# 32-row blocks substituted on GpSimd over four partitions each, one block-inverse level fewer, T from U by transposes

**Profiler page.** One profiled execution on the slowest core, in us unless ns is written; L12 is line 12 of the kernel. 1 busy time (PEld: TensorE's weight loads), 2 busy tenths in 40 slices (PEclk: granted clock), 3 DMA queues, 4 the chain that ended last, 5 costly groups with the idle time before them and its releaser, 6 DMA issues.

```text
span 696.8 us, 17753 instructions; the slowest of 8 cores (687.6 to 696.8 us)
## 1 busy us (share of the span) xinstructions
PE 666.9 (96%) x6873; PEld 477.5 (69%) x6873; DVE 458.2 (66%) x1140; ACT 329.5 (47%) x775; POOL 218.9 (31%) x473
## 2 busy tenths in 40 slices
PE   5989999999999998999999999999999999999893
PEld 3957944655676667867856677767796776898461
DVE  4899564889576634878366656787625766377754
ACT  5685343356447443583145433764214654554531
POOL 1440020656346125512511135442802621001011
PEclk9998899999999998999999999999999999999997
DMA  8754211243112103320021212201011231134002
GB/s 239 227 152 147 63 28 50 90 93 94 34 35 60 30 16 91 85 84 19 19 51 46 86 52 77 68 27 51 13 22 62 67 85 36 31 124 136 1 4 88
DMA packets 44355, 48.45 MB, mean 70 GB/s; under 512 B 27953, under 2 KB 31985, under 8 KB 44146
## 3 DMA queue, kind: packets, MB, share of 16 engines
q1 hardware_dynamic: 43840, 47.21, 24.1%
q10 hardware_dynamic: 434, 0.13, 0.1%
HBM read 40.21 MB, written 7.11 MB: 68 GB/s over the span
## 4 chain that ended last, share of the span: by engine, by line
PE 84%; DVE 5%; issue 2%; ACT 2%; DMA 1%; POOL 0%; SPq 0%; POOLq 0%; ACTq 0%; DVEq 0%
PE bank L818 50%; PE bank L1034 3%; PE bank L1059 3%; PE bank L1008 3%; PE bank L1090 2%; PE bank L959 2%; PE bank L979 2%; PE bank L1017 2%; PE bank L982 2%; PE bank L992 2%; PE bank L913 2%; PE bank L1046 2%; PE bank L924 2%; PE bank L831 2%; PE bank L963 1%
## 5 line engine op out<-in xcount | busy, mean ns | idle before, releaser
L818 PE MATMUL bank<-xTh,W 128*128 128x512 f16 (+3 forms) x944 | 282.9, 358 | 4.2 <-DVE xTl L1465 2.6
L818 PE MATMUL bank<-xTl,W 128*128 128x512 f16 (+3 forms) x472 | 167.6, 357 | 0.0
L818 PEld LDWEIGHTS bank<-xTh,W 128*128 128x128 f16 x944 | 92.6, 99 | 81.4 <-DVE xTl L1465 3.0
L818 PE MATMUL bank<-W,xTh 128*128 128x128 f16 x1280 | 114.7, 222 | 0.0
L818 PE MATMUL bank<-W,xTl 128*128 128x128 f16 x640 | 111.9, 221 | 0.0
L818 PEld LDWEIGHTS bank<-W,xTh 128*128 128x128 f16 x1280 | 101.2, 99 | 2.2 <-issue 0.8
L818 PEld LDWEIGHTS bank<-xTl,W 128*128 128x128 f16 x472 | 46.9, 99 | 27.5 <-issue 0.3
L818 PEld LDWEIGHTS bank<-W,xTl 128*128 128x128 f16 x640 | 63.5, 99 | 0.0
L1365 DVE SCALAR_TENSOR_TENSOR W<-wst,W 128x512 f16<-128x512 f32 x60 | 43.6, 755 | 26.0 <-ACT W L1097 26.0
L1782 POOL TENSOR_TENSOR A<-A,masks 128x512 f32<-128x512 f32 x16 | 21.1, 1324 | 95.0 <-DMA A<-g_scr 94.5
L1652 DVE CUSTOM_DVE_ANT_0 SC<-bank,keys 128x512 f32<-128x512 f32 (+2 forms) x64 | 38.8, 638 | 15.5 <-PE bank L1034 15.0
(11 more groups left out here) (222 smaller groups left out, 1313.3 us busy)
## 6 DMA issues: line engine op xcount, KB each, us to landing
wst<-in_w SPq DMA_DIRECT2D x30, 512.0 KB, 3.7
SC<-in_x SPq DMA_DIRECT2D x16, 512.0 KB, 5.6
A<-g_scr SPq DMA_DIRECT2D x16, 256.0 KB, 3.3
a_scr<-A SPq DMA_DIRECT2D x16, 256.0 KB, 2.0
wst<-in_w_out SPq DMA_DIRECT2D x4, 512.0 KB, 3.8
Cv<-in_w_out SPq DMA_DIRECT2D x4, 512.0 KB, 4.3
keys<-in_c_keys SPq DMA_DIRECT2D x1, 1024.0 KB, 10.0
A<-a_scr SPq DMA_DIRECT2D x64, 8.0 KB
```

The costliest lines, as they stand in the source:

```text
L818: mm = pe.matmul(dst, lhs, rhs, start=start, stop=stop)
```

**Starting point.**

- time, median of 3 runs: 699.56 us (696.34 to 701.39)
- profiled execution, its own time: 698.83 us
- its span, slowest core (3): 696.8 us; cores 687.6 to 696.8
- busy, PE / DVE / ACT / POOL: 96% / 66% / 47% / 31%
- PE busy in 0-100 us: 87.82 us, granted clock 0.93
- PE busy in 100-200, 200-300, 300-400 us: 98.45, 98.09, 99.55 us
- PE busy in 400-500, 500-600 us: 100.00, 100.00 us
- PE busy in 600-697 us: 83.03 us, granted clock 0.93
- POOL busy, whole span: 218.9 us, 473 instructions

**Task.**

```python
m = jnp.where(strict, jnp.einsum("bhncd,bhnsd->bhncs", k_beta, k) * decay, 0.0)
t_inv = lax.linalg.triangular_solve(eye + m, eye, left_side=True, lower=True)
u = t_inv @ v_beta
w = t_inv @ (k_beta * jnp.exp(g_cum)[..., None])
def step(state, xs):          # lax.scan over the chunks
    v_new = u_i - w_i @ state
    o_i = qd_i @ state + a_i @ v_new
    state = state * jnp.exp(gl_i) + kd_i.T @ v_new
```

**Change tried.** Blocks have 32 rows. A block lies on four partitions: each holds all of A's block and every fourth row of U, and GpSimd does 31 column steps of two operations on 128 partitions, in four parts that the order of its queue places one by one. A half (32 blocks) fills the buffer, so both halves use it in turn. Of each group's products only the diagonal 32x32 blocks are written to DRAM, in four transfers, and they are read four times. Only U comes back; `expand` lays out U, and a VectorE transpose of its 32x32 blocks (`turn`) makes T. `y` and `z2` have two levels, 32 and 64. AQ is gone (the product goes into E2), small buffers are merged, and the orders of all five engines are new.

```diff
@@ constants
-BB = 16
+BB = 32
 NB = P // BB
-LEVELS = 3
+LEVELS = 2
...
+SPLIT = 4
+SUB_PARTS = 4
 GH = NG // HALVES
-HB = P // HALVES
+HB = GH * GC * NB
...
-        "sub": steps("sub", heads_, range(HALVES)), "tput": steps("tput", heads_, range(HALVES)),
+        "sub": steps("sub", heads_, range(HALVES), range(SUB_PARTS)), "tput": steps("tput", heads_, range(HALVES)),
@@ the order of the queues, GpSimd's as the example (those of all five engines are new)
     "gpsimd": """
-        xq*16 gbm*3 e2 gbm gram*2 sub gram z0 expand*2 gram z1 sub gbm gram expand gbm gram pv oq sub gbm gram
-        expand e2 gbm gram expand sub pv gbm z1 expand s3*2 z0 oq gbm gram expand gram sub pv gbm gram expand e2 pv
-        z1 gbm expand gram sub expand gbm s3 oq e2 s3 z0 gbm expand gram*2 sub expand gbm gram gbm pv gram expand
-        sub s3 expand s3 pv z1 expand*2 pv z0 oq s3*2 pv
+        xq*16 gbm e2 gbm*3 gram*2 sub*2 gram sub z0 sub oq gram expand sub*4 z1 expand gbm expand gram gbm pv gram
+        gbm sub*3 gram sub expand*2 gbm gram gbm pv sub*4 gram expand e2 z1 s3*2 expand z0 gbm gram sub*4 gbm gram
+        expand pv gbm oq gram sub expand sub pv sub z1 sub expand s3 gbm*2 e2 oq gram s3 expand z0 gram gbm sub*2
+        expand gram sub*2 gbm pv expand gram sub s3 sub s3 e2 expand sub pv sub expand z1 expand pv oq z0 s3*2 pv
     """,
@@ buffers, SyncE: block out to DRAM, block in, substituted block out and in
-        A16 = sb("A16", [P, BB, BB])
-        T16 = sb("T16", [P, BB, BB])
-        U16 = sb("U16", [P, BB, BB])
-        prod16 = sb("prod16", [P, BB, BB])
-        TC = sb("TC", [P, 2, NT, BB])
+        A32 = sb("A32", [P, BB, BB])
+        U32 = sb("U32", [P, BB // SPLIT, BB])
+        prod32 = sb("prod32", [P, BB // SPLIT, BB])
+        UC = sb("UC", [P, NT, BB])
...
 
                     h, g = a
                     sp.wait_ge(a_ready, NG * h + g + 1)
-                    wait(sp, a16_in[g // GH], 16 * GC * GH * h)
-                    sp.dma_start(a_scr[g], A[:, GC * g:GC * (g + 1), :].rearrange("p c n -> p (c n)"))\
-                        .then_inc(a_out[g], 16)
+                    wait(sp, a32_in[g // GH], 16 * SPLIT * GH * h)
+                    for b in range(NB):
+                        rows = slice(BB * b, BB * (b + 1))
+                        dst = bass.AP(a_scr.tensor, a_scr.offset + (g * GC * NB + b) * BB * BB,
+                                      [[BB, BB], [NB * BB * BB, GC], [1, BB]])
+                        sp.dma_start(dst, A[rows, GC * g:GC * (g + 1), rows]).then_inc(a_out[g], 16)
                 elif kind == "gread":
                     h, g = a
-                    sp.wait_ge(a_out[g], 16 * (h + 1))
-                    wait(sp, sub_s, HALVES * (h - 1) + g // GH + 1)
-                    for c in range(GC):
-                        i = GC * g + c
-                        src = bass.AP(a_scr.tensor, a_scr.offset + g * P * GC * P + c * P,
-                                      [[BB * GC * P + BB, NB], [GC * P, BB], [1, BB]])
-                        sp.dma_start(A16[NB * i:NB * (i + 1), :, :], src).then_inc(a16_in[g // GH], 16)
+                    sp.wait_ge(a_out[g], 16 * NB * (h + 1))
+                    wait(sp, sub_s, HALVES * h + g // GH)
+                    src = a_scr[g].rearrange("(q i) -> q i", i=BB * BB)
+                    first = GC * NB * SPLIT * (g % GH)
+                    for s in range(SPLIT):
+                        dst = A32[first + s:first + GC * NB * SPLIT:SPLIT, :, :].rearrange("q i j -> q (i j)")
+                        sp.dma_start(dst, src).then_inc(a32_in[g // GH], 16)
                 elif kind == "tput":
                     h, half = a
 
-                    rows = slice(HB * half, HB * (half + 1))
                     sp.wait_ge(sub_s, HALVES * h + half + 1)
-                    wait(sp, tc_in[half], 32 * h)
-                    sp.dma_start(t_scr[0, rows], T16[rows, :, :].rearrange("p i j -> p (i j)")).then_inc(t_out[half], 16)
-                    sp.dma_start(t_scr[1, rows], U16[rows, :, :].rearrange("p i j -> p (i j)")).then_inc(t_out[half], 16)
+                    wait(sp, uc_in[half], 16 * h)
+                    for s in range(SPLIT):
+                        dst = bass.AP(t_scr.tensor, t_scr.offset + (half * HB * BB + s) * BB,
+                                      [[BB * BB, HB], [SPLIT * BB, BB // SPLIT], [1, BB]])
+                        sp.dma_start(dst, U32[s:P:SPLIT, :, :]).then_inc(u_out[half], 16)
                 elif kind == "tget":
                     h, half = a
-                    sp.wait_ge(t_out[half], 32 * (h + 1))
+                    sp.wait_ge(u_out[half], 16 * SPLIT * (h + 1))
 
                     if h:
                         sp.wait_ge(expanded, NG * (h - 1) + GH * (half + 1))
                     chunks = slice(GC * GH * half, GC * GH * (half + 1))
-                    for side in range(2):
-                        src = bass.AP(t_scr.tensor, t_scr.offset + (side * P + HB * half) * BB * BB,
-                                      [[BB, P], [NB * BB * BB, GC * GH], [1, BB]])
-                        sp.dma_start(TC[:, side, chunks, :], src).then_inc(tc_in[half], 16)
+                    src = bass.AP(t_scr.tensor, t_scr.offset + half * HB * BB * BB,
+                                  [[BB, P], [NB * BB * BB, GC * GH], [1, BB]])
+                    sp.dma_start(UC[:, chunks, :], src).then_inc(uc_in[half], 16)
@@ TensorE, z2
 
-                    wait(pe, tu, TUZ * gi + v)
+                    if v:
+                        pe.wait_ge(tu, TUZ * gi + v)
+                    else:
+                        pe.wait_ge(turned_t, gi + 1)
@@ VectorE
+                elif kind == "turn":
+                    h, g = a
+                    gi = NG * h + g
+                    dve.wait_ge(expanded, gi + 1)
+                    dve.transpose(TU[:, g % 2, 0, :, :].rearrange("p c n -> p (c n)"),
+                                  TU[:, g % 2, 1, :, :].rearrange("p c n -> p (c n)")).then_inc(turned_t, 1)
@@ GpSimd
 
-                    h, half = a
-                    pool.wait_ge(a16_in[half], 16 * GC * GH * (h + 1))
-                    wait(pool, t_out[half], 32 * h)
-                    n = 2 * BB * (HALVES * h + half)
-                    on = slice(HB * half, HB * (half + 1))
-
-                    pool.memset(fence[:], 0.0).then_inc(pool_done, 1)
-                    pool.wait_ge(pool_done, HALVES * h + half + 1)
-                    pool.tensor_copy(T16[on, :, :].rearrange("p i j -> p (i j)"), id16[on, :]).then_inc(sub_step, 1)
-                    for k in range(BB - 1):
-                        below, known = slice(k + 1, BB), slice(0, k + 1)
-                        shape = [HB, BB - 1 - k, k + 1]
+                    h, half, part = a
+                    m = HALVES * h + half
+                    n = (2 * BB - 1) * m
+                    if part == 0:
+                        pool.wait_ge(a32_in[half], 16 * SPLIT * GH * (h + 1))
+                        wait(pool, u_out[1 - half], 16 * SPLIT * (h + half))
+                        pool.tensor_copy(U32[:, :, :].rearrange("p i j -> p (i j)"), id32).then_inc(sub_step, 1)
+                    for k in range(part * BB // SUB_PARTS, min((part + 1) * BB // SUB_PARTS, BB - 1)):
+                        below, known = slice(k + 1, BB), slice(0, k // SPLIT + 1)
+                        shape = [P, k // SPLIT + 1, BB - 1 - k]
                         pool.wait_ge(sub_step, n + 2 * k + 1)
-                        pool.tensor_tensor(prod16[on, below, known], A16[on, below, k:k + 1].to_broadcast(shape),
-                                           T16[on, k:k + 1, known].to_broadcast(shape), ALU.mult).then_inc(sub_step, 1)
+                        pool.tensor_tensor(prod32[:, known, below], A32[:, None, below, k].to_broadcast(shape),
+                                           U32[:, known, k:k + 1].to_broadcast(shape), ALU.mult).then_inc(sub_step, 1)
                         pool.wait_ge(sub_step, n + 2 * k + 2)
-                        pool.tensor_tensor(T16[on, below, known], T16[on, below, known], prod16[on, below, known], ALU.add)\
+                        pool.tensor_tensor(U32[:, known, below], U32[:, known, below], prod32[:, known, below], ALU.add)\
                             .then_inc(sub_step, 1)
-                    pool.wait_ge(sub_step, n + 2 * BB - 1)
-                    pool.tensor_copy(U16[on, :, :], T16[on, :, :].rearrange("p k j -> p j k")).then_inc(sub_step, 1)
-                    pool.wait_ge(sub_step, n + 2 * BB)
-                    pool.sem_inc(sub_s, 1)
+                    if part == SUB_PARTS - 1:
+                        pool.wait_ge(sub_step, n + 2 * BB - 1)
+                        pool.sem_inc(sub_s, 1)
                 elif kind == "expand":
                     h, g = a
                     gi = NG * h + g
-                    pool.wait_ge(tc_in[g // GH], 32 * (h + 1))
+                    pool.wait_ge(uc_in[g // GH], 16 * (h + 1))
 
```

(103 more changed lines are left out.)

80 lines of the change are left out of this document (16 added, 64 removed).

**Effect.** Run time went up by 2.5%.

| | before | after |
|---|---|---|
| time, median | 697.95 us (4 runs, 694.94 to 701.39) | 716.42 us (716.36 in the profiled run) |
| span of the slowest core | 696.8 us | 714.7 us (core 5) |
| granted clock, median of each die | 0.984, 0.986 | 0.957, 0.955 |
| ratio of times | | 1.0252, 95% interval 1.0182 to 1.0322 |

The change makes the kernel slower by 2.5%.

A forecast was written before the change was run, and what follows sets the result against it. The prediction took TensorE to bound the kernel where the change acts. From 699.6 us it took 26.2 us for removed y and z2 and gave back 4 us: 677.4, said as 677 us, between 667 and 692.

The forecast's parts named there:

- the strongest way to slower: GpSimd's 13 us longer substitution starves the scan in three of eight halves; TensorE waits 39 us more, 712 us; slower: 0.08.
- What the removed level is worth: On TensorE, one y (0.59 us) and one z2 (1.05 us) fewer in each of 16 groups: 26.2 us saved.
- that is hidden as long as TensorE has projections to do: GpSimd's longer substitution stays hidden except at the start and in the last 100 us; 4 us given back.
- The length of the chain: On GpSimd, 62 chained operations instead of 30 at 366 and 354 ns: an estimated 25 us per half, up from 12.
- The rival: TensorE starved by GpSimd's 13 us longer substitution in three of eight halves: 39 us more, 712 us; slower had 0.08.
- All ways to slower together: The whole kernel slower by over 1%: chance 0.08, against 0.84 for faster by over 1%.

**Why the prediction was wrong.**

The forecast was 677 us, a gain, with 712 us as the strongest way to slower; measured were 716.42 us, a loss of 2.5%.

- **The main cause.** The substitution on GpSimd, 31 dependent column steps instead of 15, takes 29.8 us a half instead of 15.3, and the order of the queues hides only some 24 of the steps. With 16 of the 31 steps and all else unchanged the kernel took 672.14 us, with 24 it took 675.68 us, with all 31 it takes 716.42 us. The last seven steps cost 40.7 us.
- **What the removed level is worth: right, as far as the runs can tell.** The prediction had sixteen y and z2 steps at 1.64 us, 26.2 us in all, and nothing for the 16 VectorE transposes (431 to 448 ns each), the transfers and the new orders. The run with 16 column steps lay 26.4 us under the kernel before, with an interval of 3.5 us to either side. That is the net of all of these, so the 26.2 us are not measured by themselves.
- **The step that failed: "that is hidden as long as TensorE has projections to do", for which 4 us were given back.** This term was mis-sized: it measured 716.4 - 672.1 = 44 us. I took the reserve from engine shares, TensorE busy 98 to 100% and GpSimd 31%. Neither says how long a step may be late. GpSimd takes its steps in a written order, and each one behind the substitution is late by what the substitution grew. In the changed kernel TensorE waited 24.0 us for `expand`, the step that lays out the block for `y`: in 9.6 us of it the block itself was late, in 14.4 us it had long been back and its `expand` stood behind the next substitution. The kernel before with its own substitution stretched by 10.4 us a half lost 80 us, nearly the whole 83, though in seven of the eight halves its block was back 18.8 to 66.8 us before it was read. There ScalarE waited 51.6 us for the add on A that stands behind the substitution, against 7.1 us without the stretching.
- **The length of the chain: too small by 5 us a half.** The prediction had 25 us for 62 operations. They took 29.8 us with the initial copy, the other steps between the parts and 77 ns between dependent operations. Near the knee this matters most: with 24 steps a half took 24.6 us, the length that was assumed, and the kernel took 675.68 us, 3.2% less than the kernel before and near the forecast of 677. That this length could be hidden was luck: nothing in the engine shares says that 24.6 us fit and 29.8 do not.
- **The rival had the right cause and, in part by luck, nearly the right price.** It let the longer substitution starve TensorE in three of eight halves for 13 us each, 712 us. The trace shows six waits of 2.0 to 7.6 us at y, 24.0 us in all, most of them for a step stuck in the queue. Against the kernel with 16 column steps TensorE is idle for 23.0 us more, and the same 6105 matmuls are busy 21.7 us longer. All ways to slower together had a chance of 0.08.
- **The clock is no cause of its own.** The matmuls are slower because the granted clock falls to 0.69 to 0.74 in the windows around the long waits. With filler matmuls in the waits it was 1.00 there, and the kernel still took 714.41 us, since GpSimd's chain sets the pace.
- **Moving ready steps forward was no cure.** Four ready expands moved ahead of the substitution gave 725.58 us, nearly all ready steps 728.00 us.

What is not shown: whether another order, with TensorE's y steps later or the substitution's parts elsewhere, could hide the last seven steps; two orders were tried. How the 44 us divide between the late block and the steps behind the substitution is not measured either. The kernels with 16 and 24 steps also change the numbers that flow through the scan; the stretched one in the kernel before doesn't, and it points the same way.

**What to carry to other kernels.**

When work moves from a saturated engine to an idle one, don't read the reserve from the idle engine's share. List every step that stands behind that work in the engine's queue, take for each the span from the moment it is done to the moment its result is read, and compare the smallest with the added time. The span of the work's own result is not enough: it was 18.8 us or more in seven of eight halves here, and 10.4 us more still cost nearly all of their length. (The longer list is what these runs suggest; no forecast was made with it.) The cost has a knee: below it eight more steps cost 3.5 us, above it seven cost 40.7. And a run that shortens the suspected chain by leaving out some of its steps, all else kept, prices it at once and shows how far it must shrink.

**What the hardware showed that I had not expected.**

One GpSimd operation of a few dozen elements per partition takes 0.24 us or three times that, with the same shape. From the timeline of the kernel after:

```profile
174.29 0.24 POOL L1813 TENSOR_TENSOR prod<-A,U 128x28 f32<-128x28 f32 x1
...
174.58 0.68 DVE L1368 SCALAR_TENSOR_TENSOR W<-wst,W 128x512 f16<-128x512 f32 x1
174.61 0.75 POOL L1816 TENSOR_TENSOR U<-U,prod 128x28 f32<-128x28 f32 x1
```

The second GpSimd operation started 0.03 us after a VectorE operation with two inputs in SBUF and ended 0.10 us after it. The Trainium skill, "SBUF — State Buffer", section "SBUF: two separate sides", has VectorE and GpSimd share a port pair: where the VectorE instruction has two SBUF inputs and the GpSimd one reads SBUF, whichever starts first holds the pair for its whole length and the other waits. This pair of rows agrees. The scatter within a shape fits it too. Of 24 multiplications of 128x60 in this trace 21 took 0.32 or 0.33 us and three 0.66 to 0.82 us. Of all 496 operations 84, or 17%, took more than one and a half times the fastest of their shape, and every one of the 84 overlapped a VectorE instruction with two SBUF inputs, which had started first in 79 cases. Of the other 412 operations 48 overlapped one. The mean of 361 ns would be about 295 ns by the lower quartile of each shape, an estimate; times 62 that is some 4 us a half, nearly the amount by which the prediction had the chain too short. It is no reason for the miss, as the operations of the kernel before had the same mean (366 and 354 ns).
